# The first panels of an encoder layer's input projection, computed together block by block

### What is the reference?

```python
def _layer(h, norm1_g, w_in, conv_w, pool_w, pool_scale, mix_g, w_out, norm2_g, w_gate_up, w_down):
    u = _rmsnorm(h, norm1_g)
    z = u @ w_in
    ...
    a = gb * _short_conv(gc * xa, conv_w)
    p = _multiscale_pool(xp, pool_w, pool_scale)
    f = _fourier(xf)
    mix = jnp.concatenate([_rms(a), _rms(p), _rms(f)], axis=-1) * mix_g.astype(jnp.float32)
    h = h + mix.astype(h.dtype) @ w_out
    v = _rmsnorm(h, norm2_g)
    gu = v @ w_gate_up
    gate, up = gu[..., :D_FF], gu[..., D_FF:]
    return h + (jax.nn.silu(gate) * up) @ w_down
```

### Which lines change?

- `head_panels` takes the place of `panel(0)`, `panel(1)` and `panel(2)`. For the first four blocks of own tokens it multiplies each block into panels 0 and 1, then all four into panel 2; then the same for the last four blocks.
- Units 0, 1 and 2 are loaded and split in halves, in the order in which TensorE needs them.
- The sum of squares stands behind panel 3. VectorE first adds its four blocks to GpSimd's, so that the matrix of ones is multiplied once.
- `SPLIT_TO` makes unit 4 ahead of the first norm's root. `LOADED_TO` is a table of its own for what SP loads; units are loaded ahead of tiles 1 to 3, and the ones matrix later.
- Work 4 goes to bank 2, and `work_before` follows: pieces 0 to 4 wait for none, 5 for 1, 6 for 0. `prompt_meta` waits for work 4's reading as well.
- The warm-up has 21 products instead of 32.

```diff
-SPLIT_FIRST = 2
-SPLIT_TO = (3, 4, 5, 6, 7, 8, 9, 10, 12, 13, 14, 15)
+LOADED_TO = (7, 8, 9, 10, 11, 12, 13, 14, 15, 17, 18, 19, 20)
+SPLIT_FIRST = 3
+SPLIT_TO = (4, 5, 5, 6, 7, 8, 9, 10, 12, 13, 14, 15)
...
-WARM = 32
+WARM = 21
...
-        work_bank = lambda i: bank[:, i - 2 if i in (2, 3) else 6 + i % 2, :]
-        work_before = lambda i: i - 4 if i < 6 else i - 2
+        work_bank = lambda i: bank[:, i - 2 if i in (2, 3, 4) else 6 + i % 2, :]
+        work_before = lambda i: -1 if i < 5 else (1, 0)[i - 5] if i < 7 else i - 2
...
+                load_half(0, 0)
+                load_half(1, 0)
+                load_own(0)
+                load_own(1)
+                load_half(2, 0)
+                load_half(0, 1)
+                load_half(1, 1)
+                load_own(2)
+                load_own(3)
+                load_half(2, 1)
                 load_unit(3)
                 load_tile(0)
                 load_table(0)
+                sp.dma_start(cols[:, COL_ONES:COL_N], c["columns"][:, COL_ONES:COL_N]).then_inc(ones_landed, 16)
                 for t in range(1, META_TILE):
+                    load_unit(3 + t)
                     load_tile(t)
-                    load_unit(3 + t)
...
+                first_high(0, 0)
+                first_high(1, 0)
                 act.wait_ge(cols_landed, 16)
                 for k in range(KD):
-                    if k == 2:
...
+                    if k == KD // 2:
+                        first_high(2, 0)
+                        first_high(0, 1)
+                        first_high(1, 1)
...
-                split_units(1)
+                first_high(2, 1)
...
-                    split_units(SPLIT_TO[s])
-                    if s == 0:
+                    if s:
+                        split_units(SPLIT_TO[s])
+                    else:
                         square_tile(0)
+                        split_units(SPLIT_TO[0])
                         square_tile(1)
+                        scale_table(0)
                         take_root(N_IN, bank[:, IN_MS_BANK, 0:COLS], COLS, D)
-                        scale_table(0)
                         square_tile(2)
...
-                dve.tensor_tensor(newton[:, :], newton[:, :], sq_in(7), ALU.add).then_inc(sq_added, 4)
+                chain.step(dve.tensor_tensor(newton[:, :], newton[:, :], sq_in(7), ALU.add))
+                dve.wait_ge(sq_added, 4)
+                dve.tensor_tensor(ssum[:, :], ssum[:, :], newton[:, :], ALU.add).then_inc(sq_added, 4)
...
+                def head_panels():
+
+                    outs = [panel_out(s) for s in range(3)]
+
+                    def part(s, k):
+                        ins = split_product(pe, outs[s], unit(s, k), own(s, k), k == 0, k == KD - 1)
+                        if k == KD - 1:
+                            ins.then_inc(work_done, 1)
+
+                    for half in range(2):
+                        ks = range(half * KD // 2, (half + 1) * KD // 2)
+                        pe.wait_ge((w_first_lo_made, w_lo_made)[half], 2)
+                        for k in ks:
+                            pe.wait_ge(own_lo_made, k + 1)
+                            part(0, k)
+                            part(1, k)
+                        pe.wait_ge((w_first_lo_made, w_lo_made)[half], 3)
+                        for k in ks:
+                            part(2, k)
...
-                for s in range(PANELS):
+                head_panels()
+                for s in range(3, PANELS):
                     panel(s)
-                    if s == 2:
+                    if s == 3:
                         pe.wait_ge(ones_landed, 16)
-                        sum_of_squares(N_IN, bank[:, IN_MS_BANK, 0:COLS], [(sq_added, SQ_IN + KD, x) for x in (ssum[:, :], newton[:, :])])
+                        sum_of_squares(N_IN, bank[:, IN_MS_BANK, 0:COLS], [(sq_added, SQ_IN + KD, ssum[:, :])])
```

More of the change, by code:

```diff
@@ L421, in _ @@
                         load_tile(t)
-                    for u in range(((SPLIT_FIRST,) + SPLIT_TO)[s] + RAW + 1, SPLIT_TO[s] + RAW + 1):
+                    for u in range(LOADED_TO[s], LOADED_TO[s + 1]):
                         load_unit(u)
@@ L431, in _ @@
                 sp.dma_start(h1[:, :, :], c["residual"].rearrange("k p n -> p k n")).then_inc(resid_landed, 16)
[L432 removed]
+                for u in range(LOADED_TO[PANELS], UNITS):
                     load_unit(u)
@@ L1015, in work, with panel_out, own @@
                     return work_bank(i)[:, 0:n]
+                def panel_out(s):
+                    kind, n = PANEL[s][0], (COLS, NEAR, NEAR, ARCS * GATE_W)[PANEL[s][0]]
+                    out = work(work_of(s), n)
+                    return arcs(out, GATE_W) if kind == GATE_B else out
+                def own(s, k):
+                    kind = PANEL[s][0]
+                    if kind == GATE_B:
+                        return [near(x[:, k, :])[:, :, OWN - CONV_LO:OWN - CONV_LO + GATE_W] for x in (xT_hi, xT_lo)]
+                    return [x[:, k, 0:(COLS, NEAR, NEAR)[kind]] for x in (xT_hi, xT_lo)]
@@ L1042, in panel @@
+                    out = panel_out(s)
+                    for k in range(KD):
+                        ins = split_product(pe, out, unit(u, k), own(s, k), k == 0, k == KD - 1)
                     ins.then_inc(work_done, 1)
```

69 lines of the change are left out of this document (24 added, 45 removed).

### What did one profiled run look like?

One profiled execution on the slowest core, in us unless ns is written; L12 is line 12 of the kernel. 1 busy time (PEld: TensorE's weight loads), 2 busy tenths in 40 slices (PEclk: granted clock), 3 DMA queues, 4 the chain that ended last, 5 costly groups with the idle time before them and its releaser, 6 DMA issues.

```text
span 395.9 us, 6354 instructions; the slowest of 8 cores (394.9 to 395.9 us)
## 1 busy us (share of the span) xinstructions
PE 380.6 (96%) x2550; PEld 370.4 (94%) x2550; DVE 230.3 (58%) x331; ACT 182.9 (46%) x298; POOL 86.2 (22%) x110
## 2 busy tenths in 40 slices
PE   8999999999999999899999999999999999999980
PEld 3899999999999999899999999999999999999970
DVE  2678964458784685868575665656656344244205
ACT  4767755538673374743524325234242544344210
POOL 0248798413000042112121111211212001000000
PEclk9999999999999999999999999999999999999996
DMA  7999988938535333466554445444553455351004
GB/s 189 309 327 328 303 243 209 298 115 247 143 122 143 107 108 106 133 199 201 160 160 149 122 156 161 139 151 136 161 160 121 144 161 160 107 159 55 2 0 133
DMA packets 19357, 64.60 MB, mean 163 GB/s; under 512 B 2176, under 2 KB 3456, under 8 KB 19328
## 3 DMA queue, kind: packets, MB, share of 16 engines
q1 hardware_dynamic: 18752, 63.12, 52.1%
q10 hardware_dynamic: 432, 0.68, 0.6%
q0 software_dynamic: 144, 0.39, 0.4%
HBM read 62.87 MB, written 1.32 MB: 162 GB/s over the span
## 4 chain that ended last, share of the span: by engine, by line
PE 71%; POOL 9%; DVE 8%; ACT 5%; DMA 3%; issue 2%; SPq 0%; DVEq 0%; POOLq 0%; ACTq 0%
PE bank L139 22%; PE bank L141 22%; PE bank L140 22%; PE bank L1082 4%; POOL window_means_sb L466 3%; DMA own_tokens_sb<-own 3%; DVE w_lo_sb L741 2%; ACT w_hi_sb L539 2%; POOL tile_rstd_sb L459 2%; PE bank L1090 1%; POOL tile_mean_sq_eps_sb L457 1%; ACT square_junk_sb L547 1%; POOL window_sums_sb L478 1%; POOL window_sums_sb L484 1%; DVE v_lo_sb L747 1%
## 5 line engine op out<-in xcount | busy, mean ns | idle before, releaser
L741 DVE TENSOR_TENSOR w_lo_sb<-w_raw_sb,w_hi_sb 128x1024 fp32r<-128x1024 f32 (+1 forms) x90 | 123.6, 1388 | 62.8 <-ACT w_hi_sb L539 62.7
L139 PE MATMUL bank<-v_hi_sb,w_hi_sb 128*128 128x322 f32 x352 | 110.0, 312 | 1.6 <-DVE w_lo_sb L741 1.6
L141 PE MATMUL bank<-v_hi_sb,w_lo_sb 128*128 128x322 f32 x352 | 109.6, 311 | 0.0
L140 PE MATMUL bank<-v_lo_sb,w_hi_sb 128*128 128x322 f32 x352 | 109.5, 311 | 0.0
L539 ACT ACTIVATE w_hi_sb<-w_raw_sb 128x1024 fp32r<-128x1024 f32 (+1 forms) x90 | 90.7, 1027 | 1.3 <-DMA w_raw_sb<-w_in_panels 1.2
L139 PEld LDWEIGHTS bank<-v_hi_sb,w_hi_sb 128*128 128x128 f32 x352 | 66.3, 188 | 2.2 <-DVE w_lo_sb L741 2.2
L140 PEld LDWEIGHTS bank<-v_lo_sb,w_hi_sb 128*128 128x128 f32 x352 | 66.5, 189 | 0.1
L141 PEld LDWEIGHTS bank<-v_hi_sb,w_lo_sb 128*128 128x128 f32 x352 | 66.5, 189 | 0.0
L139 PE MATMUL bank<-act_hi_sb,w_hi_sb 128*128 128x322 f32 x176 | 54.8, 311 | 0.0
L140 PE MATMUL bank<-act_lo_sb,w_hi_sb 128*128 128x322 f32 x176 | 54.7, 311 | 0.0
L141 PE MATMUL bank<-act_hi_sb,w_lo_sb 128*128 128x322 f32 x176 | 54.6, 310 | 0.0
(11 more groups left out here) (139 smaller groups left out, 505.9 us busy)
## 6 DMA issues: line engine op xcount, KB each, us to landing
w_raw_sb<-w_gu_panels SPq DMA_DIRECT2D x44, 512.0 KB, 3.8
w_raw_sb<-w_down_blocks SPq DMA_DIRECT2D x22, 512.0 KB, 4.0
x_raw_sb<-x_tiles SPq DMA_DIRECT2D x20, 512.0 KB, 9.0
w_raw_sb<-w_in_panels SPq DMA_DIRECT2D x11, 512.0 KB, 11.0
w_raw_sb<-w_out_panels SPq DMA_DIRECT2D x5, 512.0 KB, 5.5
own_tokens_sb<-own SPq DMA_DIRECT2D x4, 400.0 KB, 8.0
residual_sb<-residual SPq DMA_DIRECT2D x1, 1288.0 KB, 11.0
w_raw_sb<-w_out_panels SPq DMA_DIRECT2D x3, 384.0 KB, 7.4
```

What stands on the lines that cost most here:

```text
L139: pe.matmul(out, w[0], x[0], start=first, stop=False, skip_group_check=True)
L140: pe.matmul(out, w[0], x[1], start=False, stop=False, skip_group_check=True)
L141: return pe.matmul(out, w[1], x[0], start=False, stop=last, skip_group_check=True)
L741: dve.tensor_tensor(w_lo[:, slot(u), 0:n], w_raw[:, u % RAW, 0:n], w_hi[:, slot(u), 0:n].bitcast(F32), ALU.subtract).then_inc(w_lo_made, 1)
```

### How long did it take before?

| | |
|---|---|
| median of 3 runs (lowest, highest) | 398.69 us (398.27, 399.15) |
| the profiled execution | 397.75 us |
| its span on the slowest core (core 2) | 395.9 us |
| spans of the eight cores | 394.9 to 395.9 us |
| TensorE busy | 380.6 us, 96% of the span |
| VectorE, ScalarE, GpSimd busy | 230.3, 182.9, 86.2 us |
| moved by DMA | 64.60 MB |

### What was expected?

The prediction took the chain from ScalarE's first root to the third `pooled_hi` as the bound, not TensorE. Root +1.2 and chain -1.1 summed to +0.1 us: 398.8 us, no change that can be told, range 397.1 to 400.8.

### What happened to the run time?

The edit hardly moved the run time (+0.41%).

The changed kernel takes 399.89 us (three executions: 399.88, 399.89 and 400.11), the kernel before 398.28 (median of eight, 397.46 to 399.23). The ratio is 1.0041 with an interval of 1.0024 to 1.0058: **slower by 0.4%**, 1.6 us. The forecast of 398.8 us, no change that can be told, was 1.1 us too low. Its range (to 400.8) holds the result; the own range of my case (to 399.6) does not, and the change can be told from none.

What follows compares the result with a forecast made beforehand.

Steps and rivals of the forecast that it cites:

- my case: The prediction's main case: terms sum to +0.1 us, no change that can be told; own range 398.0 to 399.6, chance 0.42.
- The chain as the bound: The 47.6 us from ScalarE's first root through VectorE and GpSimd to the third `pooled_hi` bounds the kernel, not TensorE.
- Rival C: TensorE is the bound after all and its saved 2.5 us stay: 396.2 us, chance 0.04.
- A: The experiments' name for the theory that the root's start sets the end, and arrivals set the root.
- First data and block order: TensorE's head: block 0 can start at 8.2 us under the warm-up; third pair at 15.2, its product at 16.5.
- The root, +1.2: First norm's root on ScalarE, released by TensorE's sum, moves from 25.98 to 27.2 us: +1.2 us.
- ScalarE's floor, 27.0 us: Unit 4, tile 1's square and the table ahead of the root allow it at 27.0 us; adds nothing, floors any gain.
- Two more DMA issues: Extra load issues on SP, priced at nothing because its queue is ahead of the transfers.
- The chain, -1.1: Root to third `pooled_hi` shortens by 1.1 us, as unit 4's `w_lo` no longer runs beside GpSimd's window mean.
- rival D: Unit 5's `w_lo` takes unit 4's place beside the window mean, chain stays 47.6 us: 399.9 us, chance 0.12.
- E: Rival: units 1 and 2 load slowly in halves, 1.7 us more; 400.5 us, chance 0.14; sign: root beyond 28.5 us.
- F: Rival: the 1.6 us gap costs TensorE its clock, 2.7 us; 401.5 us, chance 0.08; sign: products over 0.3 us apart.

Runs made afterwards that it cites:

- e1: The changed kernel with token tiles 1 and 2 issued ahead of weight units 4 and 5, and unit 4 split behind the root: 400.44 and 400.71 us.
- e4: The changed kernel with only unit 4's split moved back behind the root, SP's row as changed: ratio to the kernel before 1.0049 (1.0010 to 1.0088).

### Why was the prediction right or wrong?

**The chain as the bound: right.** The product behind `pool_out` kept its 7.42 us behind the third `pooled_hi`; TensorE waits 0.90 us there, and both kernels' tails hang on it. Rival C, which had the end 2.5 us earlier, is out. (Taking 0.7 us off the sum took 0.6 off the time, which A and C both have.) But the reserve was smaller than the 2.5 us that I wrote: with unit 4 behind the root 0.35 of the 0.90 us were left, and none where the clock fell, so that TensorE was the bound again on four cores.

**First data and block order.** The first product was forecast at 8.6 us "under the warm-up"; it came at 8.6 to 10.1, on six cores behind a gap of 0.2 to 2.7 us. The third pair was forecast at 15.2 us, the product at 16.5: the mean is 15.5, and core 2 has 15.47 and 16.91. The average was well met, the slowest core (16.87 us, product at 18.31) was not. From block 4 to the root I had 10.66 us, measured 10.93; the sum's term is 0.88 up to ScalarE's start, not 0.68.

**The root, +1.2: the step that failed.** It was +1.9 us on core 2 and +3.45 from the slowest core before to the slowest after. I carried one core's arrivals through the sum and called the result the slowest core's. Before, the root hung on TensorE's row, which started under a long warm-up and had gaps of at most 1.0 us, and the cores stood within 1.0 us. The change makes block 4 wait for a transfer on every core but core 0, and unit 4 and tile 1 stand ahead of the root, so the scatter of the transfers reaches the root undamped: 2.7 us.

**ScalarE's floor, 27.0 us.** On core 5, from which it was taken, it is 27.05. On core 0 it is 29.43. I had priced unit 4 ahead of tile 1 by its bytes alone (1.7 us); the mean delay is 3.4, of which 0.31 MB less moved by 24 us (5.92 instead of 6.23) are a further 1.0, and 0.7 is not accounted for. "Two more DMA issues, hidden by SP's queue being ahead of the transfers" also missed the wait that I had moved ahead of tile 1: SP stood at unit 4 from 11.8 to 14.14 us on core 0. What that wait cost by itself no run isolates, and it looks like little: in `e1` tile 1 has neither the unit nor the wait ahead of it and comes 2.5 us earlier, 1.7 for the bytes and 0.7 for 0.23 MB more moved by 24 us.

**The chain, -1.1.** Measured -0.78 on core 2 (46.85). The size was off and so was the reason. Unit 5's `w_lo` took the place of unit 4's, as rival D has it. VectorE and GpSimd of core 2:

```profile
32.73 1.62 DVE L760 TENSOR_TENSOR w_lo_sb<-w_raw_sb,w_hi_sb 128x1024 fp32r<-128x1024 f32 x1 [0.47 <-ACT w_hi_sb L549]
```

```profile
32.42 0.85 POOL L485 TENSOR_TENSOR window_sums_sb<-z_pool_sb 128x395 f32<-128x395 f32 x1 [1.11 <-DVE z_pool_sb L812]
33.34 1.69 POOL L476 TENSOR_TENSOR window_means_sb<-window_sums_sb,constant_columns_sb 32x325 f32<-32x325 f32 x1
35.11 0.19 POOL L467 TENSOR_TENSOR tile_mean_sq_eps_sb<-tile_mean_sq_sb,constant_columns_sb 128x1 f32<-128x1 f32 x1
35.38 1.54 POOL L469 TENSOR_TENSOR tile_rstd_sb<-tile_mean_sq_eps_sb,constant_columns_sb 128x1 f32<-128x1 f32 x1
37.00 0.83 POOL L488 TENSOR_TENSOR window_sums_sb<-window_sums_sb 128x385 f32<-128x385 f32 x1
...
39.85 1.11 POOL L491 TENSOR_TENSOR window_sums_sb<-window_sums_sb 128x365 f32<-128x365 f32 x1
```

GpSimd of core 2 before, the second and the third window sum:

```profile
35.24 1.49 POOL L478 TENSOR_TENSOR window_sums_sb<-window_sums_sb 128x385 f32<-128x385 f32 x1
...
38.72 0.81 POOL L481 TENSOR_TENSOR window_sums_sb<-window_sums_sb 128x365 f32<-128x365 f32 x1
```

The mean still takes 1.69 us beside unit 5's `w_lo`, against 1.91 before and 0.81 alone. The collision stayed; one fewer came behind it. Before, three `w_lo` behind the root met three operations of GpSimd: the mean, a tile's mean (0.96 us, 0.19 here) and the second window sum, which took 1.49 us and takes 0.83 here. Now two meet two, the mean and the tile's root (1.54 us, 0.55 before). By the third window sum GpSimd has gained 0.73 us on the root: 39.85 - 27.84 = 12.01 us instead of 38.72 - 25.98 = 12.74. With unit 4 behind the root again (`e4`, core 2) all three are back, and the chain is 47.58 us long:

```profile
32.77 1.91 POOL L476 TENSOR_TENSOR window_means_sb<-window_sums_sb,constant_columns_sb 32x325 f32<-32x325 f32 x1
34.86 0.95 POOL L467 TENSOR_TENSOR tile_mean_sq_eps_sb<-tile_mean_sq_sb,constant_columns_sb 128x1 f32<-128x1 f32 x1 [0.18 <-ACT square_junk_sb L557]
...
36.52 1.49 POOL L488 TENSOR_TENSOR window_sums_sb<-window_sums_sb 128x385 f32<-128x385 f32 x1
```

A `w_lo` that starts under the window sum takes 1.62 us itself, where it took 1.23, so both engines pay. The Trainium skill's exclusive lock (SBUF — State Buffer, SBUF: two separate sides) says that one of the two waits for the other's whole instruction. The trace agrees: `w_lo` ends 1.08 us behind the window sum (34.35, 33.27), and the mean ends 0.68 us behind `w_lo` (35.03), as it did before (33.40, 32.71). By these rows a collision costs what is left of the other's instruction when one wants to start. That was nearly the 1.23 us that I had worked out where both started together, as before (1.10), and less where they did not.

**The rivals.** Two signs that the prediction had named for a slower outcome showed. A root beyond 28.5 us (E) came on cores 0, 4 and 6; E's price of 1.7 us is near the 2.0 us that whole units give back by 14 us, with another mechanism. D's time, 399.9 us, is the one that was measured, but by another sum: +1.2 and nothing gained in the chain, where the slowest core shows +3.45, -0.76 and -0.5. That the number fits is luck. The Trainium skill's advice of transfers of 1 MiB and more (DMA: Bandwidth & Descriptors, Rules for kernel authors), which spoke for E, is not what decided: halves of 256 KiB behind the own tokens flow at 292 to 305 GB/s. Products 0.33 us apart past 10 us (F) came on core 0. There the ten products cost 1.5 us, of which about 1.1 went into the gap before block 4 that this core then didn't have, and the rest was covered by tile 1: in this execution F cost nothing. On two cores of `e1` and one of `e4` it set the root, and on four cores of each it took what was left of TensorE's reserve. Here the idle stretch ahead of it is not the gap before block 4 that I had looked at, but the one behind the shortened warm-up; in `e1` and `e4` it was the gap before block 4 on one core each (1.94 and 1.93 us). The price is 1.4 to 1.5 us each time, not 2.7.

TensorE's idle time between 26 and 81 us, 1.5 to 2.5 forecast, is 2.1 on core 0 (0.90, 0.47, 0.72), and 0.90 more stand at 83.72.

### What carries over to other kernels?

The time is that of the slowest core: where a change ties a release to a transfer's arrival that hung on an engine's row before, take the latest of the arrivals over all cores for the sum, not one core's. The bytes queued ahead of a transfer gave only part of its delay: 1.7 of 3.4 us. A warm-up that is cut to the mean arrival of the first data leaves the late cores an idle stretch, and one of them had the clock at 0.50 behind it. When a piece of work is moved behind a release, look at what waits further down the same engine's row: with tile 1's square behind the root the chain was 0.7 us longer.
